# First gather indices written by VectorE, zero fills and constants moved into other waits, the router product ahead of the third read-out part

### What is the reference?

```python
h = x
hn = rmsnorm(h, ln_mix)
h = h + s5_mixer(hn, ...)          # u = hn @ w_in; linear scan; z = gelu(C x + d u); v, g = split(z @ w_out); v * sigmoid(g)
h = h + hier_moe(rmsnorm(h, ln_ffn), ...)
return rmsnorm(h, ln_final)

def hier_moe(h, w_group, w_expert, w1, w3, w2):
    g_prob = softmax(xt @ w_group); g_gate, g_idx = top_k(g_prob, 1)
    e_in = (xt @ w_expert).reshape(n, 4, 8)[arange(n), g_idx]
    e_gate, e_local = top_k(softmax(e_in), 2)
    ...
    xr = xt[row_token].reshape(n_blk, 128, d)          # gather
    y  = (silu(xb @ w1[e]) * (xb @ w3[e])) @ w2[e]     # per block
    out = zeros((n, d)).at[row_token].add(yr * row_gate[:, None])
```

### What does the change do?

In the second read-out the router product of tile 7 stands directly behind its transpose, one part earlier, and ScalarE's copy of the logits with it. The loads of two x tiles stand ahead of the last table load and no longer ahead of the third to last. In the routing chain the ten constants stand ahead of the wait for the logits, eight products of 128 elements a partition are two of 512, one weight piece's low half moves from the end of the chain to the next block, and the zero fills of the two gather buffers move from the next block into the chain. The indices of the first two gathers are copied by VectorE and not by GpSimd, ahead of the low halves, and GpSimd's small operation between index and gather is left out for these two.

```diff
-            for i in range(2):
-                load_x2(TAU + i)
             for n in range(TAU + 5, NT):
+                if n == NT - 1:
+                    for i in range(2):
+                        load_x2(TAU + i)
                 load_tg(n)
...
                     if K == 1 and q == 4:
                         copy_hnT(TAU - 1)
-                    if K == 1 and q == 6:
                         copy_logits(TAU - 1)
...
-            dve.wait_ge(s_lc, NT)
             dve.wait_ge(s_tri, 10)
             dve.wait_ge(s_zt, NT)
-            dve.wait_ge(s_sq2, NT)
             (ten constants)
+            dve.wait_ge(s_lc, NT)
+            dve.wait_ge(s_sq2, NT)
...
             for mm, oo in ((rt_M1, rt_o1), (rt_M2, rt_o2)):
-                for g in range(GR):
-                    link(tt(out=mm[:, :, EG * g:EG * g + EG], in0=oo, in1=rt_og[:, :, g:g + 1].broadcast_to([P, NT, EG]),
-                            op=ALU.mult))
+                link(tt(out=mm.rearrange("p i (g j) -> p i g j", g=GR), in0=oo.unsqueeze(2).broadcast_to([P, NT, GR, EG]),
+                        in1=rt_og.unsqueeze(3).broadcast_to([P, NT, GR, EG]), op=ALU.mult))
...
             early_low(0)
+            link(nc.vector.memset(region.xg[0], 0.0))
             dve.wait_ge(s_rk, 1)
...
-            for j in range(1, EARLY):
+            for j in range(1, EARLY_LOW):            # EARLY, EARLY_LOW = 4, 3
                 early_low(j)
+            link(nc.vector.memset(region.xg[1], 0.0))
             dve.wait_ge(s_tb, 2)
-            link(nc.vector.tensor_copy(blk[:, 0:NBT],
-                                       AX2[0][0:1, 0:NBT]))
             (free, rows)
+            link(nc.vector.tensor_copy(blk[:, 0:NBT], AX2[0][0:1, 0:NBT]))
...
                     if n == TAU + 2:
                         transpose_hn(TAU - 1)
-                    if n == TAU + 3:
                         router(TAU - 1)
...
                 if later:
                     pool.wait_ge(s_xt, 2 * x - 2)
-                nc.gpsimd.tensor_copy(idx[j][:, :], token[:, bass.ds(x, 1)]).then_inc(s_idx, 1)
+                    nc.gpsimd.tensor_copy(idx[j][:, :], token[:, bass.ds(x, 1)]).then_inc(s_idx, 1)
                 pool.wait_ge(s_idx, x + 1)
-                nc.gpsimd.tensor_tensor(out=after[:, :], in0=ident[0:1, 0:1], in1=ident[0:1, 0:1], op=ALU.add)
+                if later:
+                    nc.gpsimd.tensor_tensor(out=after[:, :], in0=ident[0:1, 0:1], in1=ident[0:1, 0:1], op=ALU.add)
                 pool.indirect_dma_start(out=xg[j][:, :], ...)
...
-            pool.wait_ge(s_tok, 4)
+            pool.wait_ge(s_tok, 2)
...
-            for j in range(2):
-                nc.vector.memset(xg[j][:, :], 0.0).then_inc(s_tok, 1)
             (token, token[0:1])
+            dve.wait_ge(s_tok, 2)
+            for j in range(2):
+                nc.vector.tensor_copy(idx[j][:, :], token[:, j:j + 1]).then_inc(s_idx, 1)
-            for j in range(EARLY, NPC):
+            for j in range(EARLY_LOW, NPC):
                 low(0, j)
```

More of the change, by code:

```diff
@@ L1388 @@
 RAW, RING, NPC, PC = 4, 8, 6, 2048
-EARLY = 4
+EARLY, EARLY_LOW = 4, 3
 RAW_AT = AT["R7"][1] - RAW * PC
@@ L1408, in __init__ @@
         self.wH, self.wL = split, split[:, PC:]
+        self.xg = [self.own(f"xg{j}", 2 * RING * PC + D * j, D, F32) for j in range(2)]
         sem = lambda name: ctx.enter_context(nc.semaphore(name))
@@ L1466, in build_experts @@
         wH, wL = region.wH, region.wL
-        free = [2 * RING * PC]
+        free = [2 * RING * PC + 2 * D]
         def part(name, n, dt=F32):
@@ L1474, in part @@
             return region.own(name, at, n, dt)
-        xg = [part(f"xg{j}", D) for j in range(2)]
+        xg = region.xg
         xH = [part(f"xH{j}", D, F32R) for j in range(2)]
@@ L1712, in copy_y @@
                 nc.vector.tensor_copy(yo[j][:, BK:D], YB[:, BK:2 * BK]).then_inc(s_yV, 1)
+            nc.vector.tensor_scalar(token[:, :], rows[:, :], 0x7FFFFFFF - S, None, ALU.bitwise_and).then_inc(s_tok, 1)
+            dve.wait_ge(s_tok, 1)
+            nc.vector.tensor_scalar(token[0:1, :], rows[0:1, :], S - 1, None, ALU.bitwise_and).then_inc(s_tok, 1)
+            dve.wait_ge(s_tok, 2)
             for j in range(2):
-                nc.vector.memset(xg[j][:, :], 0.0).then_inc(s_tok, 1)
-            nc.vector.tensor_scalar(token[:, :], rows[:, :], 0x7FFFFFFF - S, None, ALU.bitwise_and).then_inc(s_tok, 1)
-            dve.wait_ge(s_tok, 3)
-            nc.vector.tensor_scalar(token[0:1, :], rows[0:1, :], S - 1, None, ALU.bitwise_and).then_inc(s_tok, 1)
-            for j in range(EARLY, NPC):
+                nc.vector.tensor_copy(idx[j][:, :], token[:, j:j + 1]).then_inc(s_idx, 1)
+            for j in range(EARLY_LOW, NPC):
                 low(0, j)
```

### What did one profiled run look like?

How to read it: one execution, slowest core, us unless ns; L and a number is a source line. 1 busy time by engine, 2 the same in 40 slices (tenths; PEclk the granted TensorE clock), 3 DMA queues, 4 the chain that set the end, 5 groups by cost and what they waited for, 6 DMA issues and landing times. The chain is left out here.

```text
span 1925.9 us, 30150 instructions
## 1 busy us (share of the span) xinstructions
PE 1722.5 (89%) x8144; PEld 1264.8 (66%) x8145; DVE 1126.6 (58%) x1474; ACT 739.7 (38%) x812; POOL 339.9 (18%) x405
## 2 busy tenths in 40 slices
PE   6997999899999799999669999999999999999900
PEld 3446544845454678888658888888788888888700
DVE  5954886155556241213847676666846766666648
ACT  3233322311111231111245565555736555555512
POOL 2110020000000000000023332232323322322225
PEclk9999999999999989999879999999999999999955
DMA  8106604720102401112258867677958776776877
GB/s 251 45 21 209 137 23 152 276 78 33 66 33 85 169 36 61 66 66 110 85 204 311 291 250 272 242 263 267 364 205 296 265 283 253 255 259 249 292 307 311
DMA packets 152427, 358.35 MB, mean 186 GB/s; under 512 B 24750, under 2 KB 33022, under 8 KB 151328
## 3 DMA queue, kind: packets, MB, share of 16 engines
q1 hardware_dynamic: 136048, 314.38, 46.1%
q0 software_dynamic: 13872, 34.26, 5.1%
q10 hardware_dynamic: 2448, 8.91, 1.2%
HBM read 308.99 MB, written 64.23 MB: 194 GB/s over the span
## 5 line engine op out<-in xcount | busy, mean ns | idle before, releaser
L1687 DVE TENSOR_TENSOR split<-raw,split (+1 forms) x188 | 430.3, 2290 | 180.3 <-ACT split L1595 170.6
L1595 ACT ACTIVATE split<-raw (+1 forms) x188 | 360.4, 1918 | 155.4 <-issue 56.9
L1798 PE MATMUL H<-split,xH 128*128 x736 | 298.7, 406 | 6.4 <-DVE split L1687 3.7
L1800 PE MATMUL H<-split,xL 128*128 x736 | 288.9, 393 | 0.0
L1799 PE MATMUL H<-split,xH 128*128 x736 | 287.6, 391 | 0.0
L1249 PE MATMUL UP<-w_out_R,hT 128*128 128x512 f32 x512 | 222.7, 593 | 2.2 <-ACT hT L610 2.2
L1089 PE MATMUL UP<-arena,hT 128*128 128x512 f32 x512 | 223.4, 595 | 0.0
L1249 PEld LDWEIGHTS UP<-w_out_R,hT 128*128 128x128 f32 x512 | 96.0, 190 | 117.5 <-issue 114.8
L1089 PEld LDWEIGHTS UP<-arena,hT 128*128 128x128 f32 x512 | 96.7, 191 | 116.0 <-issue 116.0
L1798 PEld LDWEIGHTS H<-split,xH 128*128 128x128 f32 x736 | 138.8, 189 | 43.2 <-issue 18.0
L453 POOL TENSOR_SCALAR stats<-stats 128x1 f32<-128x1 f32 x32 | 13.7, 428 | 845.3 <-ACT arena L605 595.7
(11 more groups left out here) (289 smaller groups left out, 2361.9 us busy)
## 6 DMA issues: line engine op xcount, KB each, us to landing
raw<-in_moe_w SPq DMA_DIRECT2D x384, 512.0 KB, 4.8
arena<-in_x SPq DMA_DIRECT2D x32, 512.0 KB, 4.3
arena<-y_d SPq DMA_DIRECT2D x32, 512.0 KB, 19.0
arena<-W_d SPq DMA_DIRECT2D x16, 512.0 KB, 3.3
arena<-T_d SPq DMA_DIRECT2D x16, 512.0 KB, 4.2
arena<-G_d SPq DMA_DIRECT2D x32, 256.0 KB, 5.2
h_d<-arena SPq DMA_DIRECT2D x16, 512.0 KB, 2.9
hn_d<-arena SPq DMA_DIRECT2D x16, 512.0 KB, 2.6
```

The source lines that it names most:

```text
L1595: nc.scalar.activation(out, region.raw_piece(NPC * e + j), ACT.Copy).then_inc(s_pH, 1)
L1687: sub = lambda out, a, h: nc.vector.tensor_tensor(out=out, in0=a, in1=h.bitcast(F32), op=ALU.subtract)
L1798: nc.tensor.matmul(out, aH, wH[:, at], start=start, stop=False)
L1800: return nc.tensor.matmul(out, aL, wH[:, at], start=False, stop=stop)
```

### How long did it take before?

| | before |
|---|---|
| median of 3 executions | 1921.55 us (1920.89 to 1926.99) |
| profiled execution, its own time | 1927.63 us, span 1925.9 us |
| TensorE busy | 1722.5 us (89% of the span) |
| VectorE busy | 1126.6 us (58%) |
| ScalarE busy | 739.7 us (38%) |
| granted TensorE clock, mean | 0.96 |

### Did it help?

The kernel now needs 0.8% less time.

| | before | after |
|---|---|---|
| median | 1921.55 us (1919.06 to 1926.99, 5 executions) | 1908.17 us (1903.95 to 1911.15, 5 executions) |
| ratio to before | | 0.992, 95% interval 0.9903 to 0.9936 |
| profiled execution, its own time | 1927.63 us, span 1925.9 us | 1909.07 us, span 1907.3 us |
| TensorE busy | 1722.5 us | 1720.8 us |
| GpSimd busy | 339.9 us | 336.9 us |

The kernel is faster by 0.8%, about 15 us by the ratio (12 to 19) and 13.4 by the medians. The two profiled spans differ by 18.6 us; the profiled execution of before was itself 6 us above its median, so a part of these 18.6 us is not the change's. TensorE does the same work (1722.5 and 1720.8 us busy): it waits less.

What follows compares the result with a forecast made beforehand. TensorE was taken to wait for transfers in two stretches: about 6 us from the second read-out and 10 from the routing chain and first gather, together 16 us less, 1905.5 us, between 1899 and 1913.

Steps and rivals of the forecast that it cites:

- The read-out, 6 us forecast: Second read-out: router product inside part 10's 4.99 us table wait, part 12's tables released 10 us earlier; about 6 us gained.
- what was taken off again: Second read-out: something is given back, as the last tables now come behind the x tiles; no separate size stated.
- the share given to the x tiles: Second read-out: x tiles no longer ahead of part 13's tables; most of its 3.75 us wait and slow 3.51 us products go.
- The ten constants, 2.0 us, and the eight small products made two, 0.9 us: VectorE's routing chain: constants leave it, 2.0 us; eight products of 2.58 us become two of 0.69 to 1.07, about 0.9.
- The zero fills: Next block after the routing chain: two fills of 0.91 us leave it, 1.9 us gained.
- The end of the chain, 1.3 us: Routing chain's end: three low halves (6.70 us) become two and a fill (about 5.4); 1.3 us gained.
- The indices, 4.1 to 4.7 us: Ahead of first gather: GpSimd's 4.39 us index copy and its follower go, 4.4 to 5 us, less 0.3 for VectorE's copies.
- The gather's issue, expected to stay as short beside low halves: First gather on GpSimd: an issue beside a low half stayed at 1.03 us, so it isn't expected to be held up.
- The other case of the forecast: First gather: if three low halves behind the index hold up its issue, about 6.5 us is lost, 1912 us; no chance given.
- The gain was to stay in the experts' stage: Behind the first gathered rows: needed weights are there and TensorE is nearly always busy, so the earlier start is kept.

### Why was the prediction right, and where single steps missed?

The forecast was 1905.5 us (1899 to 1913), 16 us less, 6 from the read-out and 10 from the routing chain and the first gather. Measured: 1908.17 us, 15 us less by the ratio (12 to 19).

The main cause is that two stretches in which TensorE waits became shorter, with the same work done. The second read-out took 41.5 us where it had taken 45.1 to 50.0, because the router product, moved into a wait for tables, releases a later part's tables some 10 us earlier. The routing took 57.5 us from the last logits to the first gathered rows where it had taken 65.8 to 67.6, because VectorE's chain is shorter and the first gather no longer waits for GpSimd's copy of its index. With the reordered read-out alone in the kernel before, the kernel took 8.7 us less (ratio 0.9955, 0.9942 to 0.9969); with the changes of the routing and the gather alone, 7.9 us less (0.9959, 0.9943 to 0.9975). They are two gains of about equal size, and their sum, 16.6 us, agrees with the whole.

- **The read-out, 6 us forecast.** Right in mechanism for the router product. It was to fall into the wait for the tables of part 10, the third of this read-out, and to release part 12's tables ten microseconds earlier; they were issued at 650.1 us and not at 660.7, and the waits of 1.65 and 3.75 us ahead of parts 12 and 13 were gone. The stretch took 41.0 to 41.5 us in four traces with the new order and 45.1 to 50.0 (mean 47.8) in three with the old, 6.5 us less. That this is so near the 6 is in part luck. The waits and slow products that the forecast counted add up to more than 8 us and were read from the slowest of the three old traces; what was taken off again was meant for the last part's tables, and these cost only 0.2 to 0.8 us. What was wrong is the share given to the x tiles: with the router alone moved, and the x tiles still loaded ahead of part 13's tables, the stretch took 41.0 us in its one trace and part 13 did not wait. The x tiles were issued at 654.8 us there, and the queue issued no further load until 661.4.
- **The ten constants, 2.0 us, and the eight small products made two, 0.9 us.** Right: 2.00 us of constants left the path, and the stretch that holds the products became 1.14 us shorter (16.35 to 15.21). Two operations of 512 elements took 1.42 us where eight of 128 took 2.58.
- **The zero fills.** The one moved between the first low half and VectorE's wait for TensorE's rank products (six products in the routing chain) was counted as free, since the trace of before showed 1.22 us of idle time there for an operation of 0.91. This step missed. Rows of the kernel before, then of the kernel after:

```profile
924.05 2.07 PE L1358 MATMUL AX<-arena 128*128 128x512 f32 x2 [2.87 <-DVEq L996]
924.08 2.29 DVE L934 TENSOR_TENSOR split<-raw,split 128x2048 fp32r<-128x2048 f32 x1
...
927.60 0.19 DVE L1000 TENSOR_SCALAR arena<-AX 128x32 int32<-128x32 f32 x1 [1.22 <-PE AX L1360]
```

```profile
895.08 17.51 PE L1284 MATMUL UP<-ident 128*128 128x128 f32 x140
...
910.78 2.29 DVE L934 TENSOR_TENSOR split<-raw,split 128x2048 fp32r<-128x2048 f32 x1 [0.15 <-DVE arena L994]
...
912.42 1.02 PE L1357 MATMUL AX<-arena 128*128 128x512 f32 x2
...
913.23 0.91 DVE L997 MEMSET xg<- 128x1024 f32 x1 [0.16 <-issue]
...
914.56 0.19 DVE L1000 TENSOR_SCALAR arena<-AX 128x32 int32<-128x32 f32 x1 [0.42 <-PE AX L1359]
```

  From the start of this low half to the operation behind the products it took 3.52 us in the kernel before, 2.2 in the three other traces without the fill, and 3.40, 3.40 and 3.78 in the three with it. The idle time was one trace's accident: the first pair of TensorE's wide products took 2.07 us there, in a stretch granted 0.76 of full clock, after 2.87 us without work; in the other traces it took 1.02 to 1.13, and in the three without the fill VectorE did not wait. With 3.40 the fill is paid in full. The fills cost 1.9 us in the next block, so against 1.2 paid here the move nets 0.7 and not 1.9. With 3.78, in the kernel after itself, it is otherwise: the low half ended at 913.1 us and the products at 914.4, so the fill lay in a wait. This wait is new. The 140 dummy products ahead took 17.51 us at a granted clock of 0.90 (15.88 at 1.00 in the kernel with the routing changes alone), and the shorter chain had the operands ready at about 910.8, while TensorE came to the rank products only at 912.4. The number of dummy products is still that of the longer chain, and where they run long they give back some 1.4 us of what the chain gained (an estimate: the products end at 914.4 and could have ended before the low half did, at 913.1). The forecast has no such term, and fewer dummy products were not tried.
- **The end of the chain, 1.3 us.** One of three low halves was to leave it and a fill to come in. Nearly right: from the start of these low halves to the start of the block's last operation 7.1 us became 6.1.
- **The indices, 4.1 to 4.7 us.** The mechanism was right: GpSimd's copy of an index waits for as long as VectorE's low halves run, 4.39 us beside two of them, 6.59 beside three, 0.19 beside none. Its size was too large. With VectorE's indices alone in the kernel before, the gather was issued 4.2 us earlier after the tokens, as forecast, but the rows came only 3.2 us earlier, since the issue took longer and the rows came 8.9 us after its start and not 7.9. The time fell by 3 us (ratio 0.9985, 0.9972 to 0.9999). With the indices given back to GpSimd in the kernel after, the rows came 5.8 us later, and about 4 us of the time were lost (ratio to before 0.9941, 0.9926 to 0.9956, and not 0.992, 0.9903 to 0.9936): the change puts a third low half beside the copy, so the copy has more to lose there.
- **The gather's issue, expected to stay as short beside low halves.** Partly wrong. It took 2.38 us and not 1.18, in all three traces in which VectorE makes the index, but far from the 6.7 us of the three low halves. The other case of the forecast, 1912 us if the three low halves held the issue up, did not come.
- **The gain was to stay in the experts' stage.** Right as far as the traces can tell. From the first transposes of rows to the last copy of an expert's output the seven traces take 852.9 to 856.9 us, the kernel before 855.4, the kernel with the routing changes alone 855.3. The kernel after has the longest, 856.9, so a microsecond or two given back there is not ruled out.

By steps, the routing from the last logits to the first rows took 65.8 us with the old chain (the kernel with the reordered read-out alone) and 57.5 with the new (the kernel with the routing changes alone), 8.3 us, where the forecast had 10 from one trace that was 1.8 us slow there. The shares of the single changes in it were read from the traces and not run alone, except for the indices.

The Trainium skill, SBUF — State Buffer, section "Who interferes with whom", says that a VectorE instruction with two SBUF inputs contends with a GpSimd instruction that reads SBUF. Its section "Summary: rules for kernel authors" says that the second one to issue blocks until the first finishes. The traces agree: GpSimd's copy took 4.39 us beside 4.47 us of low halves and 6.59 beside 6.68, so it waited for the whole row of low halves and not for one alone. The section "Who interferes with whom" of the Trainium skill's page SBUF — State Buffer also says, as inferred, that a `tensor_tensor` of VectorE takes only the read side of the shared ports, while generating a transfer's descriptors needs the write side. The traces agree as far as the gather went out amid the low halves, after 2.38 us; they don't say what stretched the issue to these 2.38.

### What carries over to other kernels?

A copy of a few bytes on GpSimd can last as long as the VectorE operations that started before it (4.39 us beside two low halves, 6.59 beside three, 0.19 beside none); where it stands ahead of a gather, let the engine that computed the index write it, before that engine starts anything long. A product put behind its operands, inside a wait for a transfer, is worth more than its own length when its semaphore releases a later transfer. Idle time of about a microsecond in one trace is no slot: look whether the operation that ends it ran at full clock, and take a second trace before an operation is placed there. When a chain gets shorter, count again the dummy products that run beside it: sized for the longer chain, they can end after the work that should follow them is ready.

### What did the runs show of the hardware that was not expected?

The gather's issue on GpSimd took 2.38 us and the second one 1.73 in the three kernels in which VectorE wrote the index, and 1.18 and 1.05 in the four in which GpSimd copied it and ran a small operation first. VectorE's low halves were running during the first issue in the first case and over in the second; the later issues in the loop took 1.02 to 1.05, one of them beside a low half. By the distance between starts, the instruction behind the first issue began 2.69 us after it, and 1.21 in the kernel before. Whether the low halves or the absence of the small operation makes the difference was not tried. One row speaks against the low halves: with VectorE's indices alone in the kernel before, the low halves ended at 961.2 us, in the middle of the second issue (960.35 to 962.08), and it took the same 1.73 us as where they ran beside all of it.

The same order of instructions took 45.1, 48.2 and 50.0 us in one stretch of three traces, at a granted clock of 0.96, 0.93 and 0.90 of full speed; full is 2.4 GHz, the lower level 1.2. The same 16 records of part 13's first products took 3.51 us at a granted clock of 0.55 in one trace and 2.05 us at 1.00 in another, after waits of 3.75 and 3.56 us, so a wait of this length is sometimes followed by the low clock and sometimes not.
